# Prompt attention heads in pairs, and six waits of a one-core decoder layer at other places

**Trace summary.** The page is one execution under the profiler, slowest core; times in us unless marked ns, Lnnn a source line. Parts: engine busy times, 40 slices in busy tenths (PEclk is TensorE's granted clock), DMA queues, the critical chain, the costliest instruction groups (busy, mean ns, idle before and its releaser), DMA issues.

```text
span 1494.0 us, 19882 instructions
## 1 busy us (share of the span) xinstructions
PE 1452.0 (97%) x7532; PEld 639.8 (43%) x7532; DVE 607.0 (41%) x1216; ACT 275.5 (18%) x551; POOL 41.2 (3%) x80
## 2 busy tenths in 40 slices
PE   5999998999999999999999999999999999999996
PEld 2644575666777753333333333333333333333332
DVE  4015615432553474443443344344334434433445
ACT  2112123564660041000100000010000001000002
POOL 1000000010230000000000000000000000000000
PEclk9999999999999999999999999999999999999998
DMA  9546447475997279999999999999999999999993
GB/s 357 214 169 223 172 148 250 131 266 169 306 340 258 113 290 380 426 428 428 429 428 429 428 428 428 429 429 429 429 428 429 428 428 428 429 429 428 429 427 156
DMA packets 74835, 515.18 MB, mean 345 GB/s; under 512 B 6179, under 2 KB 14937, under 8 KB 47138
## 3 DMA queue, kind: packets, MB, share of 16 engines
q1 hardware_dynamic: 69330, 497.44, 81.6%
q0 software_dynamic: 5456, 17.06, 3.2%
HBM read 507.14 MB, written 7.34 MB: 344 GB/s over the span
## 4 chain that ended last, share of the span: by engine, by line
PE 61%; DVE 1%; issue 0%; DVEq 0%
PE ps L1096 29%; PE ps L1115 15%; PE ps L1125 7%; PE ps L1069 5%; PE ps L561 3%; PE ps L1085 2%; DVE mem L2111 0%; DVE mem L2099 0%; DVE mem L2021 0%; DVE mem L2019 0%; DVE mem L2006 0%; DVE mem L2076 0%; DVE mem L2009 0%; DVE mem L2002 0%; DVE mem L2003 0%
## 5 line engine op out<-in xcount | busy, mean ns | idle before, releaser
L1096 PE MATMUL ps<-ring,mem 128*64 128x512 f32 x2048 | 446.5, 594 | 0.7 <-ACT mem L1424 0.7
L1096 PEld LDWEIGHTS ps<-ring,mem 128*64 128x64 f32 x2048 | 144.2, 137 | 300.1 <-issue 299.2
L1115 PE MATMUL ps<-ring,mem 128*64 128x512 f32 x1024 | 226.8, 595 | 0.0
L2002 DVE TENSOR_SCALAR mem<-ps 128x512 f32<-128x512 f32 x32 | 22.1, 692 | 372.3 <-PE ps L1096 372.3
L2019 DVE TENSOR_TENSOR mem<-ps,mem 128x1024 f32<-128x1024 f32 (+1 forms) x97 | 118.5, 1222 | 53.0 <-PE ps L1125 48.3
L1115 PEld LDWEIGHTS ps<-ring,mem 128*64 128x64 f32 x1024 | 70.7, 137 | 152.2 <-issue 152.2
L2021 DVE TENSOR_TENSOR mem<-mem 128x1024 f32<-128x1024 f32 (+1 forms) x97 | 118.6, 1222 | 3.3
L1428 ACT ACTIVATE mem<-mem 128x512 f32<-128x512 f32 x32 | 20.2, 630 | 510.1 <-DVE mem L2002 510.1
L1125 PE MATMUL ps<-mem 64*128 64x512 f32 (+1 forms) x396 | 109.6, 632 | 1.6 <-DVE mem L2076 0.9
L561 PEld LDWEIGHTS ps<-mem 128*128 128x128 f32 (+2 forms) x495 | 63.6, 177 | 70.9 <-issue 54.8
L1069 PE MATMUL ps<-mem 128*64 128x512 f32 (+1 forms) x384 | 92.8, 600 | 0.0
(11 more groups left out here) (337 smaller groups left out, 1098.1 us busy)
## 6 DMA issues: line engine op xcount, KB each, us to landing
ring<-in_w_gate_up SPq DMA_DIRECT2D x128, 2048.0 KB, 15.6
ring<-in_w_down SPq DMA_DIRECT2D x64, 2048.0 KB, 14.5
ring<-in_w_in SPq DMA_DIRECT2D x13, 2048.0 KB, 11.4
ring<-in_w_ada SPq DMA_DIRECT2D x12, 2048.0 KB, 11.2
ring<-in_cache_k SPq DMA_DIRECT2D x64, 256.0 KB, 4.5
ring<-in_cache_v POOLq DMA_DIRECT2D x64, 256.0 KB, 5.0
ring<-in_state_gla SPq DMA_DIRECT2D x2, 2048.0 KB, 9.5
out<-ring SPq DMA_DIRECT2D x2, 2048.0 KB, 10.9
```

Source lines behind the costliest of these rows:

```text
L1096: last = mm(out, xeT[:, 2 * (s % 2) + k, s // 2, :], w[:, k, 512 * q:512 * q + 512], start=False, stop=s == 3 and k == 1)
L1115: last = mm(ps[64 * f:64 * f + 64, 0, :], actT[:, k, s, :], w[:, k, 512 * f:512 * f + 512], start=s == 0 and k == 0, stop=s == 1 and k == 3)
```

**Starting point.**

| what | value |
| --- | --- |
| median of 3 runs | 1497.6 us (1497.43 to 1498.2) |
| profiled execution | 1495.68 us, span 1494.0 us |
| TensorE matmul busy | 1452.0 us, 97% of the span |
| VectorE, ScalarE busy | 607.0 us (41%), 275.5 us (18%) |
| chain that ended last | TensorE 61%, VectorE 1%; the costliest lines are those of the experts |
| TensorE busy, 200 to 240 us | 37.22 of 40, granted clock 0.96 |
| 240 to 260, 260 to 280, 280 to 300 us | 17.66, 20.00 and 19.83 of 20, clock 1.00 |
| 320 to 340, 360 to 380 us | 18.58 (clock 1.00) and 17.25 of 20 (clock 0.91) |
| small waits of linear attention (L682, L695; 195 to 400 us) | for VectorE 0.9 and 0.5 us, for ScalarE 0.7 and 0.5 us |
| scores of a cache batch (L878, 16 instructions) in later turns | 1.92 us |
| ScalarE's table load, mean | 1283 ns |
| one gate step (two instructions) | about 0.56 us: ten instructions start at 293.29 and the next work at 296.09 |

**Computes.**

```python
def layer_forward(x, c, ...):
    mod = jax.nn.silu(c) @ w_ada + b_ada                 # six modulation vectors
    h = rms_norm(x, g_norm1) * (1.0 + sc1) + sh1
    gq, gk, gv, gr, ga, mq, mk, mv, ba, bb = split_cols(h @ w_in, IN_SPLITS)
    ...
    o_g, s_new = gla_recurrence(q_g, k_g, v_g, log_a, gla_s0)
    o_g = rms_norm(o_g, g_gla_head).reshape(B, L, GLA_VW) * jax.nn.silu(gr)
    o_m = moba_attention(q_m, k_all, v_all, pos0)        # prompt: causal; sample: 1024 cached keys
    mix = jax.nn.sigmoid(ba) * (o_g @ w_proj_gla) + jax.nn.sigmoid(bb) * (o_m @ w_proj_moba)
    x = x + gt1 * (mix @ w_out)
    h2 = rms_norm(x, g_norm2) * (1.0 + sc2) + sh2
    return x + gt2 * moe_ffn(h2, ...)                    # top 4 of 32 experts
```

**Patch.**

- Prompt attention goes by pairs of heads. `prompt_scores(p)` does the scores of heads 2p and 2p+1 in turn, one on rows 0 to 63 and the other on rows 64 to 127, each into its own bank, with one signal for both. Values, probabilities and gate steps around it are put in another order on TensorE; ScalarE and VectorE follow by pairs.
- The third modulation group stands in units 2, 4, 5 and 6 in place of 4 to 7.
- The wait for the rotated queries and keys (`fm_sb` 29) stands behind the first scores of linear attention; the transposed keys are signalled tile by tile (`kt_ps`).
- For the first sample head, half a gate unit stands ahead of the first four deltas.
- The wait for the last gate sigmoid (`fm_sb` 45) stands in the first projection steps in place of ahead of the second cache batch.
- The first expert's bias matmuls stand half ahead of and half behind the transposes of its tokens.

```diff
--- before.py
+++ after.py
@@ -35,6 +35,7 @@
 CH = 16
 DELTAS = [4 * (j % 2) + 2 * (j // 2) + i for i in range(2) for j in range(4)]
 DELTA_BANKS = (0, 1, 2, 7)
+ADA_UNITS = (2, 4, 5, 6)
 SCORE_BANKS = (4, 2, 4, 2, 4, 4, 4, 4)
 MH, HD = 8, 64
 PAIRS = MH // 2
@@ -666,7 +667,6 @@
                 last.then_inc(fm_ps, 1)
 
 
-            pe.wait_ge(fm_sb, 29)
             pe.wait_ge(gla_d, 5)
             pe.wait_ge(tm_sb, 15)
 
@@ -715,6 +715,7 @@
                 last.then_inc(ot_ps, 1)
 
             att_scores(0)
+            pe.wait_ge(fm_sb, 29)
             for t, (t0, n) in enumerate(TILES):
                 for h in range(GH):
                     if t < 2:
@@ -722,12 +723,12 @@
                     else:
                         for f in range(2):
                             last = mm(ps[64 * f:64 * f + 64, 3, h * DK:(h + 1) * DK], elT[:, h, t0:t0 + n], ident, start=True, stop=True)
-            last.then_inc(kt_ps, 1)
+                last.then_inc(kt_ps, 1)
             for u in range(2 * GH):
                 if u + 1 < 2 * GH:
                     att_scores(u + 1)
-                if u >= GH:
-                    ada(2, u - GH)
+                if u in ADA_UNITS:
+                    ada(2, ADA_UNITS.index(u))
                 o_and_delta(u)
                 if u == GH:
                     o_transposes(0)
@@ -787,23 +788,30 @@
             for h in range(GH):
                 if h + 1 < GH:
                     sample_scores(h + 1)
-                sample_deltas(h, 0)
+                if h:
+                    sample_deltas(h, 0)
                 gate_steps(29 + h, 3, 0, 4)
-                sample_deltas(h, 1)
+                sample_deltas(h, 1 if h else 0)
                 gate_steps(29 + h, 3, 4, 8)
+                if h == 0:
+                    sample_deltas(h, 1)
                 if h + 1 < GH:
                     sample_out(h + 1)
             def gate_bank(n):
 
                 return n % 2 if n < 42 else 3
 
-            def prompt_scores(h):
-                p, q0 = h // 2, HD * (h % 2)
-                if h >= 2:
-                    pe.wait_ge(ms_max, h - 1)
-                bank = 2 + h % 2
-                mm(ps[:, bank, 0:128], mqT[q0:q0 + HD, p, 0:128], mkT[q0:q0 + HD, p, 0:128], start=True, stop=True)
-                mm(ps[:, bank, 128:384], mqT[q0:q0 + HD, p, 128:256], mkT[q0:q0 + HD, p, 0:256], start=True, stop=True).then_inc(ms_ps, 1)
+            def prompt_scores(p):
+
+                if p:
+                    pe.wait_ge(ms_max, 2 * p)
+                else:
+                    pe.wait_ge(fm_sb, 33)
+                for c0, c1, n in ((0, 128, 128), (128, 256, 256)):
+                    for hh in range(2):
+                        rows = slice(HD * hh, HD * hh + HD)
+                        last = mm(ps[:, 2 + hh, c0:c0 + n], mqT[rows, p, c0:c1], mkT[rows, p, 0:n], start=True, stop=True)
+                last.then_inc(ms_ps, 1)
 
             def prompt_probs(h):
                 pe.wait_ge(ms_exp, h + 1)
@@ -823,24 +831,27 @@
                 mm(ps[:, bank, HD:2 * HD], ptp[:, h % 2, 2 * P:3 * P], mv_tok[:, 1, hs], start=False, stop=True).then_inc(mo_ps, 1)
 
             pe.wait_ge(s_new, 9 * GH)
-            for h in range(MH):
-                n = 33 + h
-                gate_steps(n, gate_bank(n), 0, 3)
-                if h == 0:
+            for p in range(PAIRS):
+                n = 33 + 2 * p
+                gate_steps(n, gate_bank(n), 0, 4)
+                if p == 0:
                     o_transposes(2)
-                    gate_steps(n, gate_bank(n), 3, 6)
+                    gate_steps(n, gate_bank(n), 4, 6)
                     pe.wait_ge(ot_sb, 3)
-                if h >= 2:
-                    prompt_values(h - 2)
-                prompt_scores(h)
-                gate_steps(n, gate_bank(n), 3 if h else 6, KD)
-                if h:
-                    prompt_probs(h - 1)
+                else:
+                    prompt_values(2 * p - 2)
+                    gate_steps(n, gate_bank(n), 4, 6)
+                    prompt_values(2 * p - 1)
+                prompt_scores(p)
+                gate_steps(n, gate_bank(n), 6, KD)
+                gate_steps(n + 1, gate_bank(n + 1), 0, 6)
+                prompt_probs(2 * p)
+                gate_steps(n + 1, gate_bank(n + 1), 6, KD)
+                prompt_probs(2 * p + 1)
+            gate_steps(41, gate_bank(41), 0, 4)
             prompt_values(MH - 2)
-            gate_steps(41, gate_bank(41), 0, 4)
-            prompt_probs(MH - 1)
+            prompt_values(MH - 1)
             gate_steps(41, gate_bank(41), 4, KD)
-            prompt_values(MH - 1)
             gate_steps(42, gate_bank(42), 0, 4)
             pe.wait_ge(mo_sb, MH)
             for p in range(PAIRS):
@@ -913,6 +924,8 @@
                     pe.wait_ge(aux_in, 16)
                     if n:
                         pe.wait_ge(pj_sb, n)
+                    else:
+                        pe.wait_ge(fm_sb, 45)
                 for k in range(k0, k1):
                     last = mm(ps[:, 3, 0:T], aux[:, k, n * P:n * P + P], oTg[:, k, :], start=k == 0, stop=k == KD - 1)
                 if k1 == KD:
@@ -944,7 +957,6 @@
             cache_keys(1, 0, 1)
             gate_steps(44, gate_bank(44), 0, KD)
             cache_probs(0, 16)
-            pe.wait_ge(fm_sb, 45)
 
             def cache_turn(b, half, par):
 
@@ -1078,9 +1090,9 @@
                     last = tr(ps[:, 1, j * P:(j + 1) * P], x_in[:, c0:c0 + 2 * P - 1:2])
                 last.then_inc(xe_ps, 1)
 
-            def gate_up_bias(par):
-
-                for q in range(4):
+            def gate_up_bias(par, quarters=range(4)):
+
+                for q in quarters:
                     rows = slice(32 * (q // 2), 32 * (q // 2) + 32)
                     mm(ps[64 * (q % 2):64 * (q % 2) + 64, 2 + q // 2, :], sel_e[rows, par:par + 1].to_broadcast([32, BT]),
                        b_gu[rows, 512 * (q % 2):512 * (q % 2) + 512], start=True, stop=False)
@@ -1146,8 +1158,9 @@
             pe.wait_ge(bias_in, 64)
             pe.wait_ge(h2t_sb, 6)
             gather(0, 0)
-            gate_up_bias(0)
+            gate_up_bias(0, (0, 1))
             tokens_t(0)
+            gate_up_bias(0, (2, 3))
             gate_up(0, 16)
 
             gather(1, 1)
@@ -1278,7 +1291,9 @@
                 a.copy((mqT, mkT)[which][:, p, :], ps[:, n % 3, 0:T]).then_inc(fm_sb, 1)
             act.wait_ge(kt_ps, 1)
             a.copy(k_tok[:, 0, :], ps[:, 2, :]).then_inc(kt_sb, 1)
+            act.wait_ge(kt_ps, 2)
             a.copy(k_tok[:, 1, :], ps[:, 7, :]).then_inc(kt_sb, 1)
+            act.wait_ge(kt_ps, 3)
             for h in range(0, GH, 2):
                 last = a.copy(late[:, 7168 - 640 * h:7168 - 640 * h + 2 * DK], ps[:, 3, h * DK:(h + 2) * DK])
             last.then_inc(kt_sb, 1)
@@ -1312,7 +1327,7 @@
                     if t == 0:
                         act.wait_ge(d_ps, u + 1)
                         a.copy(state[:, h, :], ps[:, u % 2, 0:DV]).then_inc(s_first, 1)
-                    if u == 2 * GH - 1:
+                    if u == ADA_UNITS[-1] + 1:
                         act.wait_ge(ada_ps, 12)
                         a.copy(mod_sb, ps[:, 3, :]).then_inc(mod_rows, 1)
                     if u >= 2 * GH - 1:
@@ -1326,7 +1341,8 @@
                     act.wait_ge(mo_ps, h - 1)
                 a.copy(ptp[:, h % 2, :], ps[:, 4 + h % 2, 0:384]).then_inc(mt_sb, 1)
 
-            for h in range(MH):
+            def prompt_exp(h):
+
                 act.wait_ge(ms_max, h + 1)
                 if h >= 2:
                     act.wait_ge(mt_ps, h - 1)
@@ -1337,10 +1353,14 @@
                     last = a.activation(e[:, c0:c1], x[:, c0:c1], ACT.Exp, scale=HD ** -0.5, bias=colB[:, 2 * (h % 2) + t:2 * (h % 2) + t + 1],
                                         accum_out=colC[:, 2 * (h % 2) + t:2 * (h % 2) + t + 1])
                 last.then_inc(ms_exp, 1)
-                gate(33 + h)
-                if h:
-                    probs_t(h - 1)
-            probs_t(MH - 1)
+
+            for p in range(PAIRS):
+                gate(33 + 2 * p)
+                prompt_exp(2 * p)
+                prompt_exp(2 * p + 1)
+                probs_t(2 * p)
+                gate(34 + 2 * p)
+                probs_t(2 * p + 1)
             gate(41)
             act.wait_ge(mot_ps, 1)
             for f in range(2):
@@ -1687,7 +1707,7 @@
                 last.then_inc(ot_sb, 1)
 
             masked(0)
-            dve.wait_ge(kt_ps, 1)
+            dve.wait_ge(kt_ps, 3)
             v.memset(qm, 0.0)
             link(v.memset(att_s, 0.0))
 
@@ -1758,9 +1778,10 @@
                 last.then_inc(mo_sb, 1)
 
             for h in range(MH):
-                if h >= 2:
+                if h >= 2 and h % 2 == 0:
                     prompt_out(h - 2)
-                dve.wait_ge(ms_ps, h + 1)
+                    prompt_out(h - 1)
+                dve.wait_ge(ms_ps, h // 2 + 1)
                 if h >= 2:
```

**After the run.** The edit saved 0.97% of the run time.

The changed kernel takes 1482.9 us (median of 4 runs, 1480.9 to 1483.95) where the kernel before took 1497.5 us in the same comparison: a ratio of 0.9903, 95% interval 0.9889 to 0.9917, 14.6 us or 1.0% less. The profiled execution took 1480.9 us, with a span of 1479.2 us against 1494.0.

The account below looks back on a forecast made before the run. TensorE was taken to bound the kernel where the change acts. Terms of 3.3 + 1.3 + 0.9 + 1.6 + 1.5 + 2.4 - 1.0 + 0.3 gave 10.3 us, less 1 us: 1488.3 us forecast, range 1485.0 to 1493.5.

Parts of the forecast that it names:

- Linear attention: Its part of TensorE's stream: 1.3 us for the state, 0.9 at the first deltas and 1.5 of small waits, 3.7 in all.
- The heads: Prompt attention by pairs: 2.4 us from scores and 1.6 from value waits, less 1.0 charged, 3.0 us in all.
- waits ahead of the values: Prompt heads: the value waits, 1.6 us, would go because more work stands between copy and use.
- late probabilities: Prompt heads: only eight gate steps, about 4.5 us, lie between a pair's scores and first probabilities; 1.0 us charged against the gain.
- waits that reappear: Whole kernel: 1 us taken off the summed gain of 10.3 us for waits expected to come back.
- the wait for the state: Linear attention: earlier modulation units free ring slots sooner, so the state should have landed, 1.3 us gained.
- the wait at the first deltas: Linear attention, first sample head: half a gate unit ahead of the first deltas covers 0.9 us.
- small waits: Moved feature wait, split transposes and the modulation group at unit 2 fill some 1.5 of 2.6 us.
- Scores: Prompt heads: two row strips side by side do two heads in about 1.1 us, saving 0.6 for each pair, 2.4 us.
- The moved gate wait: Ahead of the second cache batch: the 2.6 us wait and slower block behind it mostly go, 3.3 of 4.3 us.
- The split bias: Ahead of the first expert: splitting the bias matmuls gives 0.3 of a 0.7 us wait.
- about 11 us of gaps: TensorE between 200 and 400 us: matmuls follow one another with about 11 us of gaps, each with a known releaser.

**Why the prediction was wrong.**

The direction and the kind of cause were right, the sizes were not: 9.3 us of gain were forecast (1488.3 us, range 1485.0 to 1493.5), 14.6 us came (1482.9 us). TensorE bounds the kernel (its matmuls are busy for 97% of the span), and the change made its stream between 211 and 378 us 15.3 us shorter in the traces, kept to the end. The main cause of the outcome is two parts of nearly the same size. The linear attention part lost waits (its stretch is 6.6 us shorter in the traces); with it alone put back as before, the kernel took 8.1 us more, 5.5 us of them at full clock, which is span times mean granted clock. The heads in pairs made their stretch 5.6 us shorter; with the pairs alone put into the kernel before, it took 3.6 us less, and 5.9 us less at full clock. The moved wait for the last gate sigmoid is the third, 3.1 us in the traces.

What failed is the size of two terms of the sum and of one deduction from it. Linear attention was put at 3.7 us and brought 6.6. The heads were put at 3.0 us (2.4 for scores, 1.6 for waits ahead of the values, less 1.0 for late probabilities) and brought 5.6. And 1.0 us was taken off for waits that reappear, over and above what the terms had lost already. One by one:

- **Linear attention: the waits about right in sum, and not all there was.** I took 1.3 us for the wait for the state, 0.9 for the wait at the first deltas (updates of the state) of the first sample head, 1.5 for small waits, 3.7 in all. The waits in this stretch fell from 5.1 to 1.2 us, 3.9. That the sum fits is in part luck: the state gave 0.8 (0.59 us stays), the deltas 0.95, the small waits 2.1. Two things were not in the sum. Behind a wait of 0.5 us the kernel before ran at the lower clock, and its first scores and transposes (216.56 to 221.24 us) took 4.68 us; with this part alone put back, the same work took 3.05 us behind the same wait at full clock. These 1.6 us are in the two traces compared, but that the change brought them is not shown. The remaining 1.1 us is mostly work that goes faster when it is not cut: the first eight delta instructions took 0.71 and 0.63 us in two visits of four each, and take 0.64 us in one. Some 0.4 us of it was not traced to a place.
- **Scores: the overlap is complete.** A head's scores use half of the rows of TensorE's array, and the two heads of a pair use different halves (row strips). I took 1.1 us for two heads, which no row showed, so 2.4 us saved; a pair takes 0.86 us where one head took 0.85, and 3.4 us are saved. With the two heads of each pair kept apart by a gate step (a piece of the gate product), each head took 0.85 us again and the stretch grew by 4.2 us.
- **The charge of 1.0 us for late probabilities was wrong.** I held that the eight gate steps between a pair's scores and its first probabilities are just as long as the mask, maximum, table load and exponentials. That was close: 4.1 us of such work stand against 4.4 us of gate steps, but TensorE then has no wait there, and nothing was to be charged. By pairs ScalarE loads the exponentials' table once for two heads, and the first sigmoid no longer needs a load of its own. ScalarE's timeline for the first pair after the change (the scores end at 283.44 us):

```profile
284.82 0.44 ACT L1304 ACTIVATE ring<-ps 128x320 f32<-128x320 f32 x1 [6.87 <-PE ps L777]
285.27 1.28 ACT L1353 ACT_TABLE_LOAD   x1
...
287.37 0.19 ACT L1353 ACTIVATION_READ_ACCUMULATOR mem<-mem 128x1 f32 x1
```

  The first head's exponentials are done at 287.56 us, and TensorE comes for them at 287.85: 0.3 us to spare. ScalarE has 8 instructions less in the whole kernel, 34 table loads in place of 42, and is busy 10.7 us less, about 8 table loads of 1283 ns. The Trainium skill ("ScalarE: Activation LUTs", Table sets) gives this as a rule, to batch calls by set; the trace agrees, with 8 loads less.
- **The waits ahead of the values** (1.6 us, for probabilities that ScalarE copies) went as forecast, but a gap of 0.57 us came ahead of the last gate steps. The profile shows no releaser; by its lines the kernel waits there for the sigmoid of the gate output before, which ScalarE's timeline has from 330.27 to 330.71 us, and the gate steps start at 330.80. Before the change the last head's values stood at this place. Of the 5.64 us in the heads, 3.40 are the scores and 1.59 - 0.57 the waits; the remaining 1.2 us I put down to fewer passages between gate steps, values and scores, which was not tested by itself.
- **The moved gate wait** was sized about rightly, and for the reason given: 3.3 us forecast, 3.1 in the traces. The wait of 2.58 us became one of 1.05 us, for ScalarE's copies of keys, which stand behind the sigmoid and its table load, and the 1.7 us at the lower clock went. With the wait alone put back ahead of the second cache batch, both came back and the stretch took 3.0 us more; the kernel took 1485.3 us.
- **The split bias had the wrong sign.** I counted 0.3 us gained by doing half of the first expert's bias matmuls behind the transposes of its tokens; it cost 0.24. The 0.68 us wait was covered, but the halves had run at once on two row strips and now run one after the other, 1.0 us each.
- **The 1 us taken off was not lost on the way to the end.** The experts take 947.5 us before and after, with weights coming in at about 428 GB/s in both, so the earlier start was kept.

The prediction also read about 11 us of gaps between 200 and 400 us; in the trace TensorE is idle there for 9.4 us. Its terms were read from single rows, so the sum does not hang on it.

Together: 1.6 (lower clock) + 1.1 (work no longer cut) + 0.2 (waits) in linear attention, 1.0 (scores) + 1.0 (the charge) + 0.6 (passages less the new gap) in the heads, the deduction of 1.0, less 0.2 for the gate wait, 0.5 for the bias and 0.3 for a later start, are the 5.5 us between the forecast 9.3 and the 14.8 us of the traces.

**What to carry to other kernels.**

Ahead of pricing a wait on the engine that bounds the kernel, look at the clock of the work behind it: a wait of 2.6 us cost up to 4.3, and one of 0.5 us cost 1.6 more in one trace and nothing more in another. Small matmuls on different row strips that stand together cost as much as one of them (0.86 us for two heads, 0.85 for one), so put them together, and don't split a group that already overlaps, as the bias here, where the split cost 0.24 us. And when the order is changed by pairs on one engine, count the table loads that the other engines save before charging a new wait, and charge only what is longer than the work that covers it.

**What the runs showed of the hardware that was not expected.**

- Matmuls on different row strips ran side by side whichever way they were interleaved in the program: 0.86 us alternating and 0.87 us head by head, with a 128-column matmul of the second head started 14 ns behind that of the first and ahead of the first head's 256-column one, which the kernel's lines put before it.
- The lower clock came with the wait of 2.58 us ahead of the second cache batch, towards its end or within about 1 us behind it, in all three traces that have this wait (the kernel before, the pairs alone, the wait put back), and it appeared there in none of the four without it. With the 0.52 us wait ahead of linear attention it came in two traces of three. With waits of 1.39 and 1.42 us in the kernel before it did not come, and at 80 us it came in the kernel before with TensorE busy for all of the 20 us ahead of it. So idle time alone does not tell when it falls; what does was left open.
